# Seven-product up projection: conv operands kept in PSUM, six plain units, token sums moved

### Which function is being tuned?

```python
def conv_ffn(h, w_up, conv_w, conv_b, w_down):
    u = h @ w_up                                  # (512, 1024) @ (1024, 5632)
    a, b = u[..., :D_FF], u[..., D_FF:]           # D_FF = 2816
    a = causal depthwise conv of width 3 over tokens (a, conv_w) + conv_b
    return (jax.nn.gelu(a) * b) @ w_down
```

### What was edited?

Six units are plain and 16 are done by seven products. The results of even units now stay in PSUM too, and `tap` and `conv_taps` read them there; the convolution tile has two more columns, so that the taps run over two token halves of equal length. The copy `make_11` is gone. TensorE waits for `conved` before it reuses banks 0 to 3. The token sums are spread between convolution steps of the longer plain part, GpSimd's token sum comes two units earlier, and `make_22` stands ahead of the third weight sum and of the columns of the unit before.

```diff
-U_SEVEN, SEVENS = 40, 18
+U_SEVEN, SEVENS = 42, 16
+PLAIN = 3
...
-    return 2 * jp + 4 * half
+    return 2 * (jp % 2) + 4 * half
 
 
 PARTS = ("11", "s2", "s1", "12", "s3", "s4")
-HI_PARTS = ("11", "s1", "s2", "12", "s3", "s4")
+HI_PARTS = ("11", "s1", "s2", "12", "s4", "s3")
...
-        conv = view("conv", [P, 3, S], F32, W)
-        gel = view("gel", [P, 3, S], F32, W + 3 * S * 4)
-
-        first_hi = view("first_hi", [P, 4, S], F32R, W + 6 * S * 4)
-        first_lo = view("first_lo", [P, 4, S], F32R, W + 10 * S * 4)
+        conv = view("conv", [P, 3, S + 2], F32, W)
+        gel = view("gel", [P, 3, S], F32, W + 3 * S * 4 + 32)
+
+        first_hi = view("first_hi", [P, 4, S], F32R, W + 6 * S * 4 + 32)
+        first_lo = view("first_lo", [P, 4, S], F32R, W + 10 * S * 4 + 32)
...
-            return 4 + 2 * (w // 2) + b
+            return 2 * PLAIN + 2 * (w // 2) + b
 
         def half_bank(w, name):
 
             return bank(4 * (w % 2) + ("c11", "c12", "c21", "c22").index(name), 256)
 
-        def tokens_done(w, name):
-
-            if w % 2:
-                return half_bank(w, name)
-            at = 256 * (name in ("c12", "c22"))
-            return gT[:, column(w, name in ("c21", "c22")), at:at + 256]
+        def column_bank(half, b):
+
+            return halves(banks[:, 2048 * half + 1024 * b:2048 * half + 1024 * b + 1024])[:, :, 0:256]
...
                     inc(pool.tensor_tensor(tok_sum[2][:], tok_sum[2][:], tok_spare[1][:], ALU.add), tok_3_summed)
+
+                def token_low_3():
+
                     pool.wait_ge(tok_hi_made.sem, tok_hi_made.at(l, 3))
                     inc(pool.tensor_tensor(tok_lo[2][:], tok_sum[2][:], tok_hi[2][:].bitcast(F32), ALU.subtract), tok_3_lo_made)
...
+                    if u == U_SEVEN - 2:
+                        token_sum_3()
                     if u == U_SEVEN:
-                        token_sum_3()
+                        token_low_3()
...
-                def make_11(w):
-
-                    wait_spent(act, l, w, "12")
-                    inc(act.activation(tokens_done(w, "c11"), half_bank(w, "c11"), ACT.Copy), made_11)
-
                 def tap(w, b):
 
                     f = column(w, b)
-                    if b == 0:
-                        act.wait_ge(made_11.sem, made_11.at(l, w // 2 + 1))
-                        act.wait_ge(made_12.sem, made_12.at(l, w + 1))
-                    else:
-                        act.wait_ge(made_21.sem, made_21.at(l, w + 1))
-                    inc(act.activation(conv[:, f % 3, :], gT[:, f, :], ACT.Copy, scale=vecs[:, 108 + f:109 + f]), tapped)
+                    done = made_21 if b else made_12
+                    act.wait_ge(done.sem, done.at(l, w + 1))
+                    inc(act.activation(halves(conv[:, f % 3, 0:S]), column_bank(0, b), ACT.Copy, scale=vecs[:, 108 + f:109 + f]), tapped)
 
                 token_high(0)
+                gelu_of(0)
                 token_high(1)
-                gelu_of(0)
                 gelu_of(1)
+                cast_to(U_UP + 5)
                 token_high(2)
                 gelu_of(2)
+                gelu_of(3)
+                cast_to(U_UP + 6)
                 for part in HI_PARTS[:4]:
                     part_high(0, part)
-                gelu_of(3)
+                gelu_of(4)
+                gelu_of(5)
                 for part in HI_PARTS[4:]:
                     part_high(0, part)
                 token_high(3)
...
                         part_high(w + 1, "11")
                     if after_value:
                         tap(w - 1, 1)
+                    elif w:
+                        gelu_of(column(w - 1, 1))
                     if more:
                         for part in ("s1", "s2", "12"):
                             part_high(w + 1, part)
                     if after_value:
                         gelu_of(column(w, 0))
                     if more:
+                        part_high(w + 1, "s4")
                         part_high(w + 1, "s3")
-                    if after_value:
-                        gelu_of(column(w, 1))
-                    else:
-                        make_11(w)
-                    if more:
-                        part_high(w + 1, "s4")
-                    if w in (10, 12, 14):
-                        g_parts((w - 10) // 2)
+                    if w in (8, 10, 12):
+                        g_parts((w - 8) // 2)
+                gelu_of(NF - 1)
...
-                    if jp < 2:
+                    if jp < PLAIN:
                         wait_cols(dve, l, up_psum, 2 * jp + 1, U_UP + 2 * jp + 1, b)
                         inc(dve.tensor_tensor(gT[:, f, :], gel[:, f % 3, :], bank(up_bank(jp, 1) + b), ALU.mult), gT_done)
                     else:
-                        dve.wait_ge(made_21.sem, made_21.at(l, 2 * jp - 2 - (1 - b)))
-                        dve.wait_ge(made_12.sem, made_12.at(l, 2 * jp - 2))
-                        src = banks[:, 1024 * (2 + b):1024 * (2 + b) + 1024].rearrange("p (i t) -> p i t", i=2)[:, :, 0:256]
-                        inc(dve.tensor_tensor(halves(gT[:, f, :]), halves(gel[:, f % 3, :]), src, ALU.mult), gT_done)
+                        dve.wait_ge(made_21.sem, made_21.at(l, 2 * (jp - PLAIN) + 1 + b))
+                        dve.wait_ge(made_12.sem, made_12.at(l, 2 * (jp - PLAIN) + 2))
+                        inc(dve.tensor_tensor(halves(gT[:, f, :]), halves(gel[:, f % 3, :]), column_bank(1, b), ALU.mult), gT_done)
 
                 def conv_taps(f):
 
                     jp, b = divmod(f, 2)
-                    src = bank(up_bank(jp, 0) + b) if jp < 2 else gT[:, f, :]
                     cv = conv[:, f % 3, :]
                     wcol = lambda i: vecs[:, 64 + 22 * i + f:65 + 22 * i + f]
-                    if jp < 2:
+                    if jp < PLAIN:
+                        src = bank(up_bank(jp, 0) + b)
                         wait_cols(dve, l, up_psum, 2 * jp, U_UP + 2 * jp, b)
                         if f >= 3:
                             dve.wait_ge(gelued.sem, gelued.at(l, f - 2))
-                        link(dve.tensor_scalar(cv, src, wcol(2), None, ALU.mult))
+                        link(dve.tensor_scalar(cv[:, 0:S], src, wcol(2), None, ALU.mult))
+                        link(dve.scalar_tensor_tensor(cv[:, 1:S], src[:, 0:S - 1], wcol(1), cv[:, 1:S], ALU.mult, ALU.add))
+                        inc(dve.scalar_tensor_tensor(cv[:, 2:S], src[:, 0:S - 2], wcol(0), cv[:, 2:S], ALU.mult, ALU.add), conved)
                     else:
-                        dve.wait_ge(tapped.sem, tapped.at(l, f - 3))
-                    link(dve.scalar_tensor_tensor(cv[:, 1:S], src[:, 0:S - 1], wcol(1), cv[:, 1:S], ALU.mult, ALU.add))
-                    inc(dve.scalar_tensor_tensor(cv[:, 2:S], src[:, 0:S - 2], wcol(0), cv[:, 2:S], ALU.mult, ALU.add), conved)
-
-                def token_sums():
-
-                    dve.wait_ge(aT_hi.sem, aT_hi.at(l, 40))
-                    dve.wait_ge(aT_lo.sem, aT_lo.at(l, 40))
+                        src = column_bank(0, b)
+                        dve.wait_ge(tapped.sem, tapped.at(l, f - 2 * PLAIN + 1))
+                        second, third = (halves(cv[:, i:i + S]) for i in (1, 2))
+                        link(dve.scalar_tensor_tensor(second, src, wcol(1), second, ALU.mult, ALU.add))
+                        inc(dve.scalar_tensor_tensor(third, src, wcol(0), third, ALU.mult, ALU.add), conved)
+
+                def token_sum(n):
+
                     part = lambda v, i, j: tokens_of(v, i, j).bitcast(F32)
-                    spare = tok_spare[0][:]
-                    dve.tensor_tensor(tok_sum[0][:], part(a_hi, 0, 1), part(a_hi, 0, 0), ALU.subtract)
-                    link(dve.tensor_tensor(spare, part(a_lo, 0, 1), part(a_lo, 0, 0), ALU.subtract))
-                    inc(dve.tensor_tensor(tok_sum[0][:], tok_sum[0][:], spare, ALU.add), tok_summed)
-                    for n, i, j in ((1, 1, 1), (3, 1, 0)):
-                        before = tok_sum[(n - 1) // 2]
-                        dve.wait_ge(tok_summed.sem, tok_summed.at(l, 1 + n // 2))
-                        link(dve.tensor_tensor(tok_sum[n][:], part(a_hi, i, j), before[:], ALU.subtract))
+                    if n == 0:
+                        dve.wait_ge(aT_hi.sem, aT_hi.at(l, 40))
+                        dve.wait_ge(aT_lo.sem, aT_lo.at(l, 40))
+                        spare = tok_spare[0][:]
+                        dve.tensor_tensor(tok_sum[0][:], part(a_hi, 0, 1), part(a_hi, 0, 0), ALU.subtract)
+                        link(dve.tensor_tensor(spare, part(a_lo, 0, 1), part(a_lo, 0, 0), ALU.subtract))
+                        inc(dve.tensor_tensor(tok_sum[0][:], tok_sum[0][:], spare, ALU.add), tok_summed)
+                    else:
+                        i, j, before = (1, 1, 0) if n == 1 else (1, 0, 1)
+                        dve.wait_ge(tok_summed.sem, tok_summed.at(l, before + 1))
```

(79 more changed lines are left out.)

### What does the profiler show before the change?

One profiled execution on the slowest core, in us unless ns is written; L12 is line 12 of the kernel. 1 busy time (PEld: TensorE's weight loads), 2 busy tenths in 40 slices (PEclk: granted clock), 3 DMA queues, 4 the chain that ended last, 5 costly groups with the idle time before them and its releaser, 6 DMA issues.

```text
span 1734.6 us, 27411 instructions
## 1 busy us (share of the span) xinstructions
PE 1671.5 (96%) x10513; PEld 1431.3 (83%) x10513; DVE 951.1 (55%) x1767; ACT 846.7 (49%) x1664; POOL 1033.6 (60%) x705
## 2 busy tenths in 40 slices
PE   9999999999997999899999999999999988999998
PEld 7888776888897998888888886778888888988886
DVE  3445665334398887831233457644244988788213
ACT  6326776445444544532353367755445354444322
POOL 4446776564357777765533567765534577877652
PEclk9999999999998999999999999999999999999999
DMA  6234012241321222232322331113413122232321
GB/s 220 73 114 135 26 27 60 76 155 49 109 74 57 91 98 74 86 124 98 116 90 97 103 122 48 27 38 115 141 61 98 49 73 98 74 97 72 124 97 73
DMA packets 101213, 154.42 MB, mean 89 GB/s; under 512 B 4396, under 2 KB 76380, under 8 KB 101084
## 3 DMA queue, kind: packets, MB, share of 16 engines
q1 hardware_dynamic: 98572, 147.16, 25.9%
q10 hardware_dynamic: 2512, 5.51, 0.9%
HBM read 150.56 MB, written 2.10 MB: 88 GB/s over the span
## 4 chain that ended last, share of the span: by engine, by line
PE 75%; DVE 15%; issue 6%; ACT 3%; POOL 2%; DVEq 0%; ACTq 0%; POOLq 0%
PE banks L2105 20%; PE banks L2107 20%; PE banks L2106 20%; PE banks L2420 4%; PE banks L2473 4%; PE banks L2449 4%; DVE conv L1946 3%; DVE w_sum L1981 1%; PE banks L2233 1%; DVE w_sum L1989 1%; DVE w_sum L1984 1%; DVE w_lo L1995 1%; DVE tok_sum L1961 1%; DVE tok_sum L1962 1%; DVE s_sum L1987 1%
## 5 line engine op out<-in xcount | busy, mean ns | idle before, releaser
L921 POOL TENSOR_TENSOR w_lo<-raw,w_hi 128x1024 fp32r<-128x1024 f32 (+2 forms) x190 | 463.4, 2459 | 406.7 <-ACT w_hi L1104 394.0
L1104 ACT ACTIVATE w_hi<-raw 128x1024 fp32r<-128x1024 f32 (+2 forms) x192 | 187.4, 1018 | 323.2 <-PE banks L2107 312.3
L2105 PE MATMUL banks<-w_hi,a_lo 128*128 128x512 f32 (+1 forms) x864 | 332.5, 385 | 0.1
L2107 PE MATMUL banks<-w_hi,a_hi 128*128 128x512 f32 (+1 forms) x864 | 330.1, 382 | 0.0
L2106 PE MATMUL banks<-w_lo,a_hi 128*128 128x512 f32 (+1 forms) x864 | 330.0, 382 | 0.0
L2105 PE MATMUL banks<-a_hi,w_lo 128*128 128x256 f32 (+1 forms) x768 | 246.1, 320 | 36.5 <-DVE banks L2012 26.4
L2107 PE MATMUL banks<-a_hi,w_hi 128*128 128x256 f32 (+1 forms) x768 | 243.1, 317 | 0.0
L2106 PE MATMUL banks<-a_lo,w_hi 128*128 128x256 f32 (+1 forms) x768 | 242.7, 316 | 0.0
L1000 POOL TENSOR_TENSOR w_lo<-w_sum,w_hi 128x512 fp32r<-128x512 f32 x108 | 165.3, 1544 | 97.5 <-DVE s_sum L1987 97.5
L2105 PEld LDWEIGHTS banks<-a_hi,w_lo 128*128 128x128 f32 x768 | 150.7, 196 | 49.3 <-issue 41.0
L2105 PEld LDWEIGHTS banks<-w_hi,a_lo 128*128 128x128 f32 x864 | 162.3, 188 | 32.7 <-issue 1.7
(11 more groups left out here) (322 smaller groups left out, 3603.3 us busy)
## 6 DMA issues: line engine op xcount, KB each, us to landing
raw<-in_ffn_w_up SPq DMA_DIRECT2D x44, 1024.0 KB, 5.1
raw<-in_ffn_w_down SPq DMA_DIRECT2D x20, 1024.0 KB, 4.9
raw<-in_w_in SPq DMA_DIRECT2D x19, 1024.0 KB, 5.0
raw<-in_x_wk SPq DMA_DIRECT2D x8, 1024.0 KB, 5.5
raw<-in_x_wv SPq DMA_DIRECT2D x8, 1024.0 KB, 4.8
raw<-in_x_wq SPq DMA_DIRECT2D x8, 1024.0 KB, 5.3
raw<-in_x_wo SPq DMA_DIRECT2D x8, 1024.0 KB, 4.9
raw<-in_cmp_wk SPq DMA_DIRECT2D x4, 1024.0 KB, 5.1
```

The costliest lines, as they stand in the source:

```text
L921: inc(pool.tensor_tensor(lo_half(u, half), raw_half(u, half), hi_half(u, half).bitcast(F32), ALU.subtract), lo_made, n)
L1104: inc(act.activation(hi_half(u, half), raw_half(u, half), ACT.Copy), hi_made)
L2105: pe.matmul(dst, st_lo, mv_hi, start=first, stop=False, skip_group_check=shared)
L2107: return pe.matmul(dst, st_hi, mv_hi, start=False, stop=last, skip_group_check=shared)
```

### How long did it take before?

| | |
|---|---|
| profiled execution | 1736.33 us, span 1734.6 us |
| TensorE busy | 1671.5 us (96%) |
| VectorE busy | 951.1 us (55%) |
| ScalarE busy | 846.7 us (49%) |
| GpSimd busy | 1033.6 us (60%) |
| chain that ended last | PE 75%, DVE 15%, issue 6% |
| TensorE idle before 256-column matmuls of line 2105, released by VectorE's line 2012 (`make_22`) | 26.4 us |
| end of the up projection's seven-product part, first layer | about 749 us into the span |

### What did the forecast say?

The prediction took TensorE's own pace to bound the pairs once VectorE's order stopped holding them up. Pairs 20 us, plain ninth pair 1.5 and start 5 made 26 us a layer, 53 in all: 1683 us, 1664 to 1708 (8 in 10).

### Faster or slower?

Change in run time: -2.8%.

The kernel after takes 1687.64 us (median of 4 runs, 1687.39 to 1688.92) against 1735.76 us for the kernel before (4 runs on the same chip): ratio 0.9724, 95% interval 0.9707 to 0.9741, 48.1 us less. The prediction was 1683 us, with 1664 to 1708.

The account below looks back on a forecast made before the run.

Parts of the forecast that it names:

- Main cause, the taps: Seven-product pairs, VectorE: a tap reading PSUM takes 750 ns, one reading the SBUF copy 1780; about 4 us less a pair.
- The addition ahead of the taps: Seven-product pairs: moving the addition ahead of the taps helps remove TensorE's wait for it, 26.4 us over both layers.
- VectorE's work per pair: Seven-product part: four taps reading PSUM take about 4 us off VectorE's 19.23 us busy in a pair.
- Pairs of 21.3 us: Seven-product part: pairs fall from 23.80 us to 21.3 us, TensorE's own pace, 2.5 us less on each of eight.
- The start: Start of the seven-product part: more plain work hides token sums, 5 us less a layer; plain ninth pair, 1.5 us less.
- The forecast of 20 us a layer from the pairs: Seven-product part: 2.5 us less on each of eight pairs, 20 us a layer.
- The way to a slower kernel: Seven-product part: held banks of even units stretch pairs to 26 us, time 1759 us; slower by over 0.2% had chance 0.03.

### Why was the prediction right, and in which step it was wrong?

The forecast was 1683 us, the measured time 1687.64 us, from 1735.76 us. Direction, size and main cause were right. One step had the wrong sign, two terms had the wrong size, and their errors partly cancelled; that the total came out within 5 us is luck to that extent. In what follows a pair is two units of the seven-product part, and the taps are VectorE's two multiply-and-add steps of the convolution for a column, four in a pair.

**Main cause, the taps: right.** The prediction said that a tap which reads PSUM takes 750 ns where one on the SBUF copy takes 1780, and that this shortens the pairs. The taps took 746 and 752 ns (medians) after the change. With the results of even units put back into SBUF the kernel took 1723.38 us, 35.7 us more than the kernel after; with nothing changed but the taps' operand, read from an SBUF tile, it took 1724.6 us. That is the largest part of the measured gain: in the seven-product part VectorE works beside GpSimd, which makes the low parts of the weights in SBUF. In the kernel before, the third tap, which read two SBUF tensors, took 1.64 to 1.68 us beside GpSimd. At the end of the part, where GpSimd was idle from 742.2 to 746.2 us, the same instruction took 0.75 us:

```profile
739.34 1.67 DVE L1947 SCALAR_TENSOR_TENSOR conv<-gT,vecs,conv 128x510 f32<-128x510 f32 x1
...
744.07 0.75 DVE L1947 SCALAR_TENSOR_TENSOR conv<-gT,vecs,conv 128x510 f32<-128x510 f32 x1
```

After the change, with one of the two tensors in PSUM, the taps took 0.74 to 0.75 us at all times. The Trainium skill, page "SBUF — State Buffer", section "Who interferes with whom", says that a VectorE instruction with two SBUF inputs contends with a GpSimd instruction that reads SBUF, and one with at most one SBUF input, outside the 2-port perf modes, does not; the traces agree on both, 1.64 to 1.68 us against 0.75.

**The addition ahead of the taps: wrong.** The prediction said that the change removes TensorE's wait for the addition `make_22`, on which the seventh product builds, "twice over", by the order and by the shorter taps. The order gains nothing. Moved alone in the kernel before, the addition cost 11.9 us (1746.98 us); moved back in the kernel after it gave 13.5 us (1674.14 us). The wait was real, 26.4 us over both layers, but a sign of the long taps ahead of the addition. In its new place the addition pushed the third weight sum by 0.42 us into GpSimd's next low part, so that the sum took 1.73 us and not 0.68, once a unit. With that sum alone put back ahead of the addition, and so of GpSimd, the kernel took 1680.13 us, so this collision cost 7.5 us. Another 3.5 us are two waits of 1.75 us at the head of the down projection, where VectorE idled before the addition with the last taps still to do. The cause of the last 2.5 us is open.

**VectorE's work per pair: wrong.** The prediction took 4 us off the 19.23 us that VectorE was busy in a pair. It was 19.93 us in the kernel after. The taps gave 2.9 us a pair and not 4, because the 1780 ns was a median over the part: in these pairs one of the four taps took about 0.76 us before the change as well. And the three weight sums, which had run mostly in GpSimd's pauses or started ahead of it, now met it and grew by 4.3 us a pair; VectorE's own low part gave back 0.6. With the addition in its old place only the third sum is short again, 0.68 us; the first and second stay at 1.44 and 1.60. So pairs of 21.10 us had VectorE as their limit, not TensorE; with the addition in its old place a pair took 20.83 us.

**Pairs of 21.3 us: right in size, by luck.** They took 21.10 us at first, and 21.9 us each over the whole part of 174.9 us, with its head, its end and the pairs that also prepare the down projection. The prediction called 21.3 us TensorE's own pace, from a window of 21.70 us to 749.00 that it read as the last pair. That window runs 1.4 us into the down projection, which starts at 747.58; the last pair starts here:

```profile
727.34 0.36 PE L2105 MATMUL banks<-a_hi,w_lo 128*128 128x256 f32 x1 [0.44 <-DVE banks L2012]
```

Its 168 matmuls took 20.2 us, so TensorE's pace lay about 1 us below the forecast, and the order on VectorE held the pairs above it.

**The start: right in kind, too small.** The prediction gave 5 us a layer for token sums hidden behind two more plain units, and 1.5 us for the pair that they replace: 13 us in all. With the start of before put back the kernel took 1706.17 us, so it was 18.5 us. TensorE's busy time from 520 to 540 us went from 14.00 us at clock 0.83 to 20.00 us at clock 1.00. The 5 us were read from this window alone, and the loss went on behind it: from TensorE's first matmul of the seven-product part to the first `make_22` took 13.22 us at clock 0.80 before and 8.08 us at clock 1.00 after. With the 4.0 us that two plain units lost before, the start gave 9.2 us in the first layer.

**The clock: not separated.** Pairs ran at clock 0.93 before and at 1.00 after. In the kernel before with the addition moved alone they ran at 1.00 too, and two pairs took 47.53 us against 47.49; but VectorE was busy 4.95 us longer in them, so no run tells what the clock alone gave.

**The sum.** Run by run from before: the addition moved +11.9 us, then the results in PSUM (with the order of ScalarE's steps that goes with them) 1746.98 to 1706.17, -40.8 us, then the start -18.5 us: 1687.6 us. The forecast of 20 us a layer from the pairs is about what the results in PSUM gave; the 11.9 us that the order cost were not in it, and the start made up for 5.5 of them. The traces say the same by stage. The first layer's up projection, from its first 512-token matmul on, gained 25.9 us where the forecast had 26: 9.2 us at the start (forecast 5), 18.6 us from the pairs and the plain units in place of the ninth (forecast 21.5), less 1.9 us at the end of the part, which the forecast did not have. The second layer gained 25.5 us, and all that lies outside these two stretches became 2.6 us longer. The way to a slower kernel, pairs of 26 us because banks are held until the taps have read them, did not come: no wait of TensorE for the banks shows in the pairs.

### What carries over to other kernels?

Where VectorE and GpSimd work side by side, price each VectorE instruction by where its tensors lie and what GpSimd does at that moment: one input in PSUM made a tap immune, 0.75 us in place of 1.7. A wait at the end of a long chain names the last step, not the cause; moving that step ahead of others only helps if those others don't fall into a worse moment. Before reordering, look at what runs right behind the old place: a sum that just slips through before the other engine starts is worth more than an addition made early.

### What did the runs show of the hardware that I had not expected?

- The 512-element weight sum of two SBUF tensors went from 0.68 to 1.73 us when it started 0.11 us after a GpSimd instruction; started 0.22 us before one, it kept its 0.68 us.
- Of two instructions that meet in this way, the one that started first kept its time and the other ended late. In the kernel after, GpSimd's low part from 597.74 us took its 1.29 us although the sum started 0.11 us behind it. The sum ended 0.55 us after that low part, and GpSimd's next low part, started while the sum was still there, ended 1.16 us after the sum, 1.75 us in all. (The timeline merges the two low parts into one row of 3.00 us.)
- A granted clock of 1.00 in place of 0.93 came with pairs of the same length in one kernel (47.53 us against 47.49 for two), where VectorE's busy time grew from 38.23 to 43.18 us.
